# Two of seven products join the third on a second Winograd level in chunks two to six, with token sums and row scalings in other gaps

## What was changed

In chunks two to six (j from 1 to 5) p7 and p5 are split on a second level too, each over both jobs at once in the even job, in three parts. GpSimd makes four more sums for each of them, VectorE joins each in a buffer of its own and adds the odd job's half from there. The second-level token sums of p4 are made ahead of the first job and no longer inside it; those of p7 and p5 are made inside the first and second job. The squares of the attention rows stand one gap later each, the row scalings begin at the sixth job (o_norm) in place of the fifth, and every second-level token sum is two operations of 160 columns in place of one of 320. TensorE waits ahead of the output projection for the last read of the bank that it takes.

```diff
@@ -91,15 +91,28 @@
 EARLIER = (32, 32, 0, 0, 32, 32)
 
 
-DEEP = "p4"
 PARTS = (("p1", "p6"), ("p7", "p5"), ("p2", "p3", "p4"))
+WIDER = range(1, 6)
+
+
+def deep_names(j):
+
+    return ("p7", "p5", "p4") if j in WIDER else ("p4",)
+
+
 FILLS = []
-for _q in range(FJOBS):
-    for _name in PRODUCTS:
-        if _name != DEEP:
-            FILLS.append((_q, _name, None))
-        elif _q % 2 == 0:
-            FILLS += [(_q, _name, _part) for _part in range(len(PARTS))]
+SUMS_DONE = {}
+_sums = 0
+for _j in range(len(FEATURES)):
+    SUMS_DONE[(_j, "first")] = _sums = _sums + 4
+    for _name in deep_names(_j):
+        SUMS_DONE[(_j, _name)] = _sums = _sums + 4
+    for _q in (2 * _j, 2 * _j + 1):
+        for _name in PRODUCTS:
+            if _name not in deep_names(_j):
+                FILLS.append((_q, _name, None))
+            elif _q % 2 == 0:
+                FILLS += [(_q, _name, _part) for _part in range(len(PARTS))]
 FILL = {fill: n for n, fill in enumerate(FILLS)}
 FC, FEV = {}, {}
 for _fill in FILLS:
...
         first_p, second_u, third_u = at(9728, 256), at(9984, 256), hots[:, 512:768]
-        deep = hots[:, 256:256 + T]
+        deep = {"p4": hots[:, 256:256 + T], "p7": at(Z + 10240, T), "p5": at(Z + 10240 + T, T)}
+        wider_w = {name: at(Z + 10240 + 2 * T + 768 * n, 768).rearrange("p (s k f) -> p s k f", s=3, k=2) for n, name in enumerate(("p7", "p5"))}
+        wider_t = {"p7": at(Z + 14336 - 1280, 1280).rearrange("p (s k t) -> p s k t", s=4, k=2),
+                   "p5": at(Z + 14336, 960).rearrange("p (s k t) -> p s k t", s=3, k=2)}
+        wider_last = (ropeC[:, HALF:HALF + QUARTER], ropeS[:, HALF:HALF + QUARTER])
         lanes_c = hots[:, 0:KT * ADA_LANE].rearrange("p (k l) -> p k l", l=ADA_LANE)
         hot_homes = [hots[:, 512:768], ropeS[:, 0:256], ropeS[:, 256:512], ropeC[:, 256:512], at(Z + 3584, 2 * SLOTS)]
         slot_hot = [home.rearrange("p (j s) -> p j s", j=2) for home in hot_homes]
...
 
-        def deep_weights(w, n):
-            return w[:, 2 * (n // 2):2 * (n // 2) + 2, 256 + P * (n % 2):256 + P * (n % 2 + 1)]
-
-        def deep_tokens(src, n):
-            return src[:, 2 * (n // 2):2 * (n // 2) + 2, HALF + QUARTER * (n % 2):HALF + QUARTER * (n % 2 + 1)]
+        def deep_weights(name, raw, made):
+            if name == "p4":
+                w11, w21, w12, w22 = (raw[:, 4 + 2 * d:6 + 2 * d, 256 + P * i:256 + P * (i + 1)] for d in range(2) for i in range(2))
+                return w11, w12, w21, w22, [raw[:, 2 * (n // 2):2 * (n // 2) + 2, 256 + P * (n % 2):256 + P * (n % 2 + 1)] for n in range(4)]
+            w = made[:, {"p7": 2, "p5": 0}[name]]
+            w11, w21, w12, w22 = (w[:, 2 * d:2 * d + 2, P * i:P * (i + 1)] for d in range(2) for i in range(2))
+            new = wider_w[name]
+            return w11, w12, w21, w22, [w21, new[:, 0], new[:, 1], new[:, 2]]
+
+        def deep_tokens(name, src, sums_):
+            s_ = sums_[:, {"p4": 3, "p7": 2, "p5": 0}[name]]
+            s11, s12, s21, s22 = ([s_[:, 2 * d + k, QUARTER * t:QUARTER * (t + 1)] for k in range(2)] for d in range(2) for t in range(2))
+            if name == "p4":
+                new = [[src[:, 2 * (n // 2) + k, HALF + QUARTER * (n % 2):HALF + QUARTER * (n % 2 + 1)] for k in range(2)] for n in range(4)]
+            else:
+                new = [[wider_t[name][:, n, k] for k in range(2)] for n in range(4 if name == "p7" else 3)]
+                if name == "p5":
+                    new.append(list(wider_last))
+            return s11, s12, s21, s22, new
...
 
-            def deep_weight_sum(w, step, value):
-                w11, w12, w21, w22 = (w[:, 4 + 2 * d:6 + 2 * d, 256 + P * i:256 + P * (i + 1)] for i in range(2) for d in range(2))
-                made = [deep_weights(w, n) for n in range(4)]
+            def deep_weight_sum(name, j, step):
+                w11, w12, w21, w22, made = deep_weights(name, raw_slot[j % 2], sum_slot[j % 2])
                 out, a_, b_, op = ((made[2], w11, w21, sub), (made[0], w21, w22, add), (made[1], made[0], w11, sub),
                                    (made[3], w12, made[1], sub))[step]
-                if step != 1:
+                value = SUMS_DONE[(j, name)] - 4
+                if step == 0:
+                    pool.wait_ge(s_fs, SUMS_DONE[(j, "first")])
+                    if name != "p4" and j > WIDER[0]:
+                        pool.wait_ge(s_fp, fill_done(2 * j - 2, name, len(PARTS) - 1))
+                else:
                     pool.wait_ge(s_fs, value + step)
                 nc.gpsimd.tensor_tensor(out, a_, b_, op).then_inc(s_fs, 1)
...
                 for step in range(4):
-                    weight_sum(raw_slot[j % 2], sum_slot[j % 2], step, s_fs, 8 * j)
-                for step in range(4):
-                    deep_weight_sum(raw_slot[j % 2], step, 8 * j + 4)
+                    weight_sum(raw_slot[j % 2], sum_slot[j % 2], step, s_fs, SUMS_DONE[(j, "first")] - 4)
+                for name in deep_names(j):
+                    for step in range(4):
+                        deep_weight_sum(name, j, step)
 
...
-                act.wait_ge(s_fp, fill_done(q, "p1"))
-                if q:
-                    act.wait_ge(s_fuse, q)
-                A(p1, product_psum(q, "p1"), ACT.Copy).then_inc(s_fc, 1)
-                oT_copies(q, range(0, 6))
-                if q % 2 == 0:
-                    act.wait_ge(s_fp, fill_done(q, DEEP, 0))
-                    if q:
-                        act.wait_ge(s_used, q)
-                    A(deep[:, 0:QUARTER], product_psum(q, DEEP, 0)[:, 0:QUARTER], ACT.Copy).then_inc(s_fc, 1)
-                oT_copies(q, range(6, 7))
+                for step, name in enumerate(PRODUCTS):
+                    if name == "p1":
+                        act.wait_ge(s_fp, fill_done(q, "p1"))
+                        if q:
+                            act.wait_ge(s_fuse, q)
+                        A(p1, product_psum(q, "p1"), ACT.Copy).then_inc(s_fc, 1)
+                    elif q % 2 == 0 and name in deep_names(q // 2):
+                        act.wait_ge(s_fp, fill_done(q, name, 0))
+                        if q:
+                            act.wait_ge(s_used, q)
+                        A(deep[name][:, 0:QUARTER], product_psum(q, name, 0)[:, 0:QUARTER], ACT.Copy).then_inc(s_fc, 1)
+                    oT_copies(q, range(step, step + 1))
                 if kind in ("gc", "ga"):
                     dst = {"gc": merged, "ga": mixT}[kind]
                     act.wait_ge(s_fev, FEV[(q, "p3", None)])
@@ -1206,7 +1243,7 @@
 
             for q in range(FJOBS):
                 feature_job(q)
-                if q == 2:
+                if q == 3:
                     act.wait_ge(s_oss, 1)
                     A(ostat[:, 40:80], ostat[:, 0:40], ACT.Sqrt, bias=eps[:, :], scale=1.0 / P).then_inc(s_osd, 1)
             for j in range(2 * NT):
...
 
-            def deep_token_sums(sums_, src, step, made):
-                s11, s12, s21, s22 = (sums_[:, 3, 2 * d:2 * d + 2, QUARTER * t:QUARTER * (t + 1)] for d in range(2) for t in range(2))
-                out = [deep_tokens(src, n) for n in range(4)]
-                dve.wait_ge(made, 4 + step)
+            def deep_token_sums(name, sums_, src, step, made, value):
+                s11, s12, s21, s22, out = deep_tokens(name, src, sums_)
+                dve.wait_ge(made, value + step)
                 a_, b_ = ((s12, s11), (s22, out[0]), (s22, s12), (s21, out[1]))[step]
-                V.tensor_tensor(out[step], a_, b_, sub).then_inc(made, 1)
+                for k in range(2):
+                    last = V.tensor_tensor(out[step][k], a_[k], b_[k], sub)
+                last.then_inc(made, 1)
 
             first_scale(0)
...
                 for half in range(2):
-                    tmp = qk_s[half]
+                    tmp = at(Z + 15360 + 512 * half, 512)
                     o_v = o_tok[:, i, 512 * half:512 * (half + 1)]
...
+                def read(name, *sums_):
+                    if name in deep_names(q // 2):
+                        if q % 2 == 0:
+                            join_deep(name)
+                        product = deep[name][:, HALF * (q % 2):HALF * (q % 2 + 1)]
+                    else:
+                        dve.wait_ge(s_fp, fill_done(q, name))
+                        product = product_psum(q, name)
+                    for out, value in sums_:
+                        last = V.tensor_tensor(out, product, value, add)
+                    if name in deep_names(q // 2):
+                        link(last)
+                    else:
+                        last.then_inc(s_fev, 1)
...
                 has_read("p6")
-                read("p7", u3, u2).then_inc(s_fev, 1)
+                read("p7", (u3, u2))
                 between(1)
                 has_read("p7")
-                read("p5", block(n1, HALF, T, c22), u3)
-                read("p5", u2, u2).then_inc(s_fev, 1)
```

(111 more changed lines are left out.)

## The computation

```
z = h @ w_in                                  # h: 640 x 1024
cb, cc, cx, q, k, v, gc, ga = jnp.split(z, idx, axis=-1)
y_conv = (cb * short_conv3(cc * cx, conv_w)) @ w_conv_out
o = rms_norm(o, subln_g) * (1.0 - lam_init)   # o: attention output
y_attn = o.reshape(b, l, V_COLS) @ w_attn_out
mixed = jax.nn.sigmoid(gc) * y_conv + jax.nn.sigmoid(ga) * y_attn
x = x + gate1 * (mixed @ w_o)                 # then the routed experts
```

## Where the time went without the edit

| what | value |
|---|---|
| time, median of 3 | 1195.13 us |
| profiled execution: time / span | 1194.57 us / 1192.8 us |
| TensorE busy | 1138.6 us (95%) |
| VectorE, GpSimd, ScalarE busy | 576.4, 396.2, 229.4 us |
| feature stage, 360 to 785 us: TensorE, VectorE, GpSimd busy | 419.92, 244.51, 181.48 us of 425 |
| the four VectorE operations that join one second-level product (412.16 to 415.0 us) | 0.31, 0.33, 0.49, 0.66 us |
| VectorE idle ahead of the first feature job's first addition | 4.17 us, until 365.37 |
| chain that ended last | PE 86%, DMA 8%, DVE 3% |

### Its profile

The page is one execution under the profiler, slowest core; times in us unless marked ns, Lnnn a source line. Parts: engine busy times, 40 slices in busy tenths (PEclk is TensorE's granted clock), DMA queues, the critical chain, the costliest instruction groups (busy, mean ns, idle before and its releaser), DMA issues.

```text
span 1192.8 us, 15084 instructions
## 1 busy us (share of the span) xinstructions
PE 1138.6 (95%) x5942; PEld 720.6 (60%) x5943; DVE 576.4 (48%) x1114; ACT 229.4 (19%) x492; POOL 396.2 (33%) x345
## 2 busy tenths in 40 slices
PE   3999999999998999999999999999979999999995
PEld 2666777777776777777777777755544333333432
DVE  3654477454785785386444545645583121211121
ACT  4222366223570001100110011002111111111000
POOL 1585400568005354254444444200002123223222
PEclk9999999999998999999999999999969999999998
DMA  9965020022200222222212225531169999999982
GB/s 352 338 209 204 21 80 6 14 71 80 80 1 1 72 70 73 71 71 71 71 71 71 71 71 196 209 141 71 71 247 374 414 405 411 401 407 403 403 316 29
DMA packets 54007, 200.88 MB, mean 168 GB/s; under 512 B 5616, under 2 KB 6192, under 8 KB 47792
## 3 DMA queue, kind: packets, MB, share of 16 engines
q1 hardware_dynamic: 47056, 185.20, 40.1%
q0 software_dynamic: 6272, 13.13, 4.3%
q10 hardware_dynamic: 608, 1.58, 0.3%
HBM read 189.36 MB, written 18.91 MB: 175 GB/s over the span
## 4 chain that ended last, share of the span: by engine, by line
PE 86%; DMA 8%; DVE 3%; POOL 1%; issue 1%; ACT 0%; POOLq 0%; SPq 0%; DVEq 0%
PE psum L2375 29%; PE psum L2158 12%; PE psum L2575 6%; PE psum L2462 5%; DMA arena<-in_w 4%; PE psum L2394 4%; PE psum L2279 4%; PE psum L2135 4%; PE psum L2339 3%; PE psum L2651 2%; PE psum L2637 2%; PE psum L2599 2%; DMA weight_ring<-in_w 2%; PE psum L2577 2%; PE psum L2083 2%; PE psum L2313 1%
## 5 line engine op out<-in xcount | busy, mean ns | idle before, releaser
L2375 PE MATMUL psum<-arena,weight_ring 128*128 128x320 f32 x864 | 238.8, 433 | 0.8 <-DVE arena L1616 0.8
L808 POOL TENSOR_TENSOR weight_ring<-weight_ring 128x512 f32<-128x512 f32 x80 | 105.1, 1314 | 305.5 <-DMA weight_ring<-in_w_in 170.9
L2375 PEld LDWEIGHTS psum<-arena,weight_ring 128*128 128x128 f32 x864 | 163.0, 190 | 66.6 <-DVE arena L1616 1.1
L2375 PE MATMUL psum<-x,weight_ring 128*128 128x320 f32 x480 | 133.1, 432 | 0.0
L809 POOL TENSOR_TENSOR weight_ring<-weight_ring 128x512 f32<-128x512 f32 x80 | 113.4, 1417 | 0.0
L2375 PEld LDWEIGHTS psum<-x,weight_ring 128*128 128x128 f32 x480 | 90.7, 190 | 37.0
L2158 PE MATMUL psum<-weight_ring,x 128*128 128x256 f32 x384 | 88.0, 380 | 0.0
L2575 PE MATMUL psum<-weight_ring,arena 128*32 128x512 f32 x512 | 77.1, 593 | 3.2 <-DMA weight_ring<-in_w 1.3
L2158 PEld LDWEIGHTS psum<-weight_ring,x 128*128 128x128 f32 x384 | 71.7, 190 | 11.3 <-issue 1.1
L1616 DVE TENSOR_TENSOR arena<-psum,arena 128x320 f32<-128x320 f32 x96 | 45.8, 487 | 59.3 <-PE psum L2375 58.5
L2462 PE MATMUL psum<-weight_ring,arena 128*128 128x512 f32 x160 | 72.0, 597 | 0.5 <-DVE arena L1682 0.5
(11 more groups left out here) (360 smaller groups left out, 1744.7 us busy)
## 6 DMA issues: line engine op xcount, KB each, us to landing
arena<-in_w SPq DMA_DIRECT2D x22, 2048.0 KB, 19.5
weight_ring<-in_w SPq DMA_DIRECT2D x21, 2048.0 KB, 24.2
weight_ring<-in_w_in SPq DMA_DIRECT2D x15, 2048.0 KB, 8.4
arena<-in_w_ada SPq DMA_DIRECT2D x6, 2048.0 KB, 12.7
x<-in_w SPq DMA_DIRECT2D x5, 2048.0 KB, 24.0
x<-in_x_sample SPq DMA_DIRECT2D x2, 2048.0 KB, 12.3
arena<-in_w_ada SPq DMA_DIRECT2D x4, 1024.0 KB, 14.4
weight_ring<-in_w_ada SPq DMA_DIRECT2D x4, 1024.0 KB, 14.3
```

Source lines behind the costliest of these rows:

```text
L808: nc.gpsimd.tensor_tensor(out[:, 0:2], a_[:, 0:2], b_[:, 0:2], op)
L2375: last = mm(out, w[:, k, :], src[:, k, :], start=(k == 0), stop=(k == 3))
```

## A guess before measuring

The prediction took TensorE to set the time in the feature stage. From 1195.1 us it took 5.1 for moved products and 6.7 for the first job's gap and low clock, and added 2.6 of waits: 1185.9 us, range 1181.5 to 1191.5.

## On the chip

The kernel now needs 0.53% more time.

The kernel became slower: 1201.76 us (median of 5 runs, 1201.11 to 1202.66) against 1195.0 us of before in the same session (5 runs). The ratio is 1.0053, with a 95% interval of 1.0039 to 1.0068. The forecast was 1185.9 us.

The account below looks back on a forecast made before the run.

Parts of the forecast that it names:

- Two products at second level: Chunks two to six: each moved product takes TensorE 3.80 us in place of 4.31, saving 5.1 us in all.
- The p4 token sums: First job: VectorE's fourth second-level sum releases TensorE's gap; making the sums ahead of the job saves 6.7 us.
- The new bank waits: Chunk three's odd job and chunk six: added joins and a row scaling bring 2 to 3 us, 2.6 in the sum.
- The wait of 0.83 us: Chunk three's odd job before the change: TensorE stands still 0.83 us while VectorE is busy 13.62 of 14 us.
- The strongest way to slower: VectorE's lag stops TensorE 5 us each in chunks three and six, clock lowered, gap moves: 1201 us; chance of slower 0.06.
- the 3 us for that gap: In the slower case, the token sums' gap from the first job only moves to another job, 3 us.
- two joins of 1.8 us a chunk: Each moved product adds a VectorE join of 1.8 us; two joins, 3.6 us, counted in chunk three's odd job.

## Looking back

### Why the prediction was wrong

The change made the kernel 0.53% slower (1201.76 against 1195.0 us, interval 0.39 to 0.68%), where 1185.9 us was forecast. The main cause is a backlog on VectorE in chunks three and six, made long by GpSimd running beside it. It stops TensorE, which waits for banks that VectorE has not read, and a lowered clock follows the long stops: 17.9 us in these two chunks, 1.0 of which was there before. The forecast had 2.6 us of new waits. With GpSimd's sums beside these chunks' convolutions cut to a few columns, the waits of the whole stage fell from 18.4 to 2.7 us.

- **Two products at second level save 0.51 us each, 5.1 us for ten.** Right: in the changed kernel two of them take 7.61 us, 3.80 each, against 4.31.
- **The p4 token sums, made inside the first job, cost 4.25 us of idle TensorE and 2.5 us of low clock, and moving them ahead of the job takes both away.** Right. With that part of the change alone, and no chunk wider, the kernel took 1187.97 us, 7.5 us less than the one before. About 1.0 us of this is not the token sums' but an old wait in chunk three, which went as well; a row scaling of 1.80 us that used to stand ahead of the reads it waited for stands elsewhere in that kernel. The row named GpSimd as releaser of the gap; that VectorE's sum ended 0.1 us before the resumption was the better sign.
- **The new bank waits are 2 to 3 us in chunks three and six together.** This is the step that failed. They were 16.9 us (17.9 less the old 1.0). The two long ones alone were 5.29 and 4.42 us, and the first-level records behind them ran 3.1 and 1.8 us late at granted clocks of 0.59 and 0.72. That VectorE's lag would stop TensorE in these chunks was right; its size and its place were not. The forecast looked at chunk three's odd job and counted joins and a row scaling. The long stops came in the even jobs, behind the convolution, which the forecast did not count. The wait of 0.83 us that it read for the odd job was already of this kind: it ended with a read that stood behind a convolution group of 5.91 us and a row scaling of 1.80 us. The sum of the stage is 18.4 - 6.9 (the gap and its lowered clock) - 1.0 (the old wait of chunk three) - 5.1 = +5.4 us, and 6.0 were measured.
- **The strongest way to slower was two stops of 5 us in these chunks with a lowered clock: 1201 us.** That way happened, except that the token sums' gap did not come back (0.30 us in its place). It had been given too small a chance. That its time is so near to the measured one is in part luck: the 3 us for that gap were not there, the waits were 16.9 and not 15 us, and 1.35 us came from ahead of the stage.

Why the waits were mis-sized can be taken apart.

First, VectorE's load was counted as two joins of 1.8 us a chunk. These stretches, each from 360 to 600 us, are of the kernel before, of the changed one, and of the one with no chunk wider, in that order. The columns are length, then PE, PEld, DVE, ACT and POOL busy.

```profile
360.00:600.00 240.00, 234.92 (x1003) 176.19 (x1002) 152.20 (x248) 23.02 (x43) 111.14 (x94) 0.99 0.19 62
```

```profile
360.00:600.00 240.00, 227.44 (x1094) 179.44 (x1093) 188.53 (x304) 24.85 (x51) 137.31 (x127) 0.98 0.18 62
```

```profile
360.00:600.00 240.00, 240.00 (x1035) 179.60 (x1034) 150.41 (x262) 23.54 (x44) 112.59 (x96) 1.00 0.19 62
```

In this stretch the wider form gives VectorE 38 us (188.53 less 150.41). The changed kernel gets less far in it; over the whole executions it is 44.8 us (615.5 less 570.7), about 9 us a chunk, for 1.0 us a chunk saved on TensorE. By groups of operations, 17.9 us are the ten joins, 9.6 the new token sums, 7.2 longer operations of the convolution, and about 9.3 the thirty additions that used to read PSUM and now read the joined product in SBUF. The operations of the addition's line in the changed kernel (count, then min/median/max ns) show what that means:

```profile
L1682 DVE TENSOR_TENSOR arena<-psum,arena x74: 473/491/493, 371.3 to 796.0; 128x320 f32<-128x320 f32 x74
...
L1682 DVE TENSOR_TENSOR arena<-arena x22: 482/752/1554, 401.9 to 556.1; 128x320 f32<-128x320 f32 x22
```

Fed from PSUM, an addition takes at most 493 ns; with both inputs in SBUF, up to 1554 ns.

Second, the convolutions are such SBUF operations, and they stand in the worst place. Four of them take 2.06 us when GpSimd is idle and 5.84 beside its weight sums. Before the change one of the two groups in chunk three's even job was as long (5.91 us, the other 2.06), and a wait of 0.83 us was all it cost. In the changed kernel both groups ran beside GpSimd (5.84 and 3.68 us). With GpSimd's sums for the next chunk cut to a few columns and the change otherwise whole, both fell to 2.06 us and the stage's waits from 18.4 to 2.7 us. This is the strongest evidence for the cause. It says that GpSimd's work makes the backlog long, and not that the sums which the change added do: at chunk six the sums beside the convolution belong to chunk seven, which is not wider, and the wait was still 4.42 us.

Third, the rhythm. A wider chunk's odd job takes TensorE 8.6 us in place of 12.9, while VectorE's convolutions are there in both jobs. TensorE leaves chunk two sooner, so chunk four's weights land sooner and GpSimd's sums of them begin sooner, 8.6 us after TensorE's leaving both before and after the change. VectorE comes to its next convolution 13.4 us after that moment in place of 5.6, and so meets the sums with both groups. And in the even job the join of p7 stands behind a convolution, with three banks held by p7 and three more by p5, so TensorE soon has none left. With chunks three and six left on the first level the waits were 10.7 us (1195.09 us in all), with chunks two and five left so 6.8 us (1189.9 us). With all ten products moved and the convolutions behind the joins they were 6.7 us (1191.37 us); there the convolution groups also met fewer of GpSimd's sums, so it is not shown how much the order brought by itself. No single one of these places is the whole cause, and taking the wider form out entirely was the fastest of all kernels tried (1187.97 us).

Left open: why the changed kernel is 1.35 us late already near 49 us, and whether the wider form of chunks two and five does its harm by the shorter odd job or by the joins that it gives VectorE.

### What to carry to other kernels

A saving on the busiest engine has to be paid for by the slack of the engine that empties its banks, job by job and not on average. Count that engine's work in the shortest job and in the one after it, at the durations that its operations have while GpSimd runs. Look too at what the change turns from a PSUM read into an SBUF read, and at what starts sooner when the busiest engine finishes sooner: here it was GpSimd's next sums, which then ran beside VectorE's convolutions. Where two changes come together, time the one with the clear gap alone: here it was worth 7.5 us, and the other lost 13.8.

### What the runs showed of the hardware

Operations of VectorE with both inputs in SBUF were up to 3.2 times as long beside GpSimd (1554 against 482 ns), and those with one input in PSUM were never longer (473 to 493 ns, 74 of them). The four operations of a convolution group, 2.06 us alone, took 5.84 us beside GpSimd, 1.46 us each, about as long as one of GpSimd's sums there (1.30 to 1.59 us). An operation with one tensor input in SBUF (tensor_scalar, 128x640) grew as well, from 0.54 to as much as 1.44 us. The Trainium skill, "SBUF — State Buffer", section "SBUF: two separate sides", says that VectorE and GpSimd hold a common port pair as an exclusive lock, which a VectorE operation with two SBUF inputs takes part in against a GpSimd operation that reads SBUF. These durations agree with it. GpSimd was slowed in turn, but by less: half of its weight sums of 128x512 took 1.27 us or less, four beside the group of 5.84 us took 1.30 to 1.59 us, and the longest of the changed kernel took 2.26 us.

After a stop of 5.3 us the records ran at a granted clock of 0.59 over the next 7.3 us. In the kernel with chunks three and six left on the first level, eight records behind a stop of 4.7 us took 4.43 us, 0.554 each against 0.269, at a granted clock of 0.50, which is 1.2 GHz. But after a stop of 2.1 us in the same kernel no slow stretch followed. After one of 2.6 us, in the kernel with chunks two and five on the first level, the next sixteen records took 1.6 us more than at full pace. The Trainium skill, "TensorE: Matmul & The Clock Gate", section "Part 1: The HAM clock gate", names two clock states, 1.2 and 2.4 GHz; the pace of these eight records agrees with the lower one.
